# One accumulator in memory for the expert rows of a two-layer mixture-of-experts block, with the second layer's gate and residual folded into what is added

**Trace summary.** The page is one execution under the profiler, slowest core; times in us unless marked ns, Lnnn a source line. Parts: engine busy times, 40 slices in busy tenths (PEclk is TensorE's granted clock), DMA queues, the critical chain, the costliest instruction groups (busy, mean ns, idle before and its releaser), DMA issues.

```text
span 3347.2 us, 49808 instructions
## 1 busy us (share of the span) xinstructions
PE 3095.0 (92%) x14848; PEld 2212.1 (66%) x14848; DVE 1749.6 (52%) x2578; ACT 1366.1 (41%) x1975; POOL 613.9 (18%) x759
## 2 busy tenths in 40 slices
PE   6899999999998999999999599999998799999995
PEld 3467877899655776666666346877764577666663
DVE  1354471222263766666666436462425577666665
ACT  2253351112134555555555335352213455555553
POOL 0000310000052332222322000020004222222221
PEclk9999999999999999999999799999999899999997
DMA  6320113333418999999999510112333899999994
GB/s 250 107 89 8 54 46 107 132 128 130 143 60 329 352 364 350 346 356 358 356 355 337 188 52 1 36 53 80 94 129 135 317 360 345 341 355 349 338 342 137
DMA packets 223555, 703.58 MB, mean 210 GB/s; under 512 B 55650, under 2 KB 103940, under 8 KB 169268
## 3 DMA queue, kind: packets, MB, share of 16 engines
q1 hardware_dynamic: 174628, 596.20, 46.7%
q0 software_dynamic: 47376, 100.60, 12.4%
q10 hardware_dynamic: 1440, 5.24, 0.4%
HBM read 669.93 MB, written 98.31 MB: 230 GB/s over the span
## 4 chain that ended last, share of the span: by engine, by line
PE 63%; DMA 24%; DVE 6%; issue 2%; ACT 2%; POOL 1%; SPq 1%; POOLq 0%; ACTq 0%; DVEq 0%
DMA region_v<-in_w_exp_up 12%; DMA ring<-in_w_exp_up 9%; PE ps L817 6%; PE ps L824 6%; PE ps L826 6%; PE ps L825 6%; PE ps L898 5%; PE ps L846 5%; PE ps L869 4%; PE ps L1103 4%; PE ps L871 4%; PE ps L870 4%; PE ps L1008 3%; PE ps L1029 3%; DMA region_k<-in_w_exp_up 2%
## 5 line engine op out<-in xcount | busy, mean ns | idle before, releaser
L869 PE MATMUL ps<-region_h_split,region_q_split 128*128 128x512 f32 x846 | 349.4, 413 | 65.2 <-DVE ring_split L1536 25.6
L1974 POOL DMA_INDIRECT acc<-region_q,idx_out x141 | 226.3, 1605 | 949.6 <-DVE region_q L1569 814.2
L846 PEld LDWEIGHTS ps<-con,region_c 128*128 128x128 f32 x1686 | 225.7, 167 | 130.6 <-issue 81.0
L826 PE MATMUL ps<-region_x_split,ring_split 128*128 128x384 f32 (+2 forms) x800 | 282.3, 353 | 0.0
L1194 ACT ACTIVATE region_h<-ps 128x256 f32<-128x256 f32 x141 | 54.0, 383 | 558.2 <-PE ps L871 558.2
L846 PE MATMUL ps<-con,region_c 128*128 128x128 f32 x1686 | 252.5, 278 | 28.5 <-DMA region_c<-h_rows,idx_in 22.8
L1536 DVE TENSOR_TENSOR ring_split<-ring,region_h_split 128x1024 fp32r<-128x1024 f32 x210 | 244.4, 1219 | 28.0 <-ACT region_h_split L1171 27.8
L898 PE MATMUL ps<-ring,region_c 128*128 128x512 f32 x560 | 252.0, 593 | 1.0 <-DVE region_c L1548 1.0
L869 PEld LDWEIGHTS ps<-region_h_split,region_q_split 128*128 128x128 f32 x846 | 160.0, 189 | 114.3 <-DVE ring_split L1536 32.7
L1171 ACT ACTIVATE region_h_split<-ring 128x1024 fp32r<-128x1024 f32 x210 | 206.4, 1047 | 34.6 <-DMA ring<-in_w_exp_up 34.4
L870 PE MATMUL ps<-ring_split,region_q_split 128*128 128x512 f32 x560 | 219.2, 391 | 0.0
(11 more groups left out here) (324 smaller groups left out, 6792.6 us busy)
## 6 DMA issues: line engine op xcount, KB each, us to landing
ring<-in_w_exp_gate SPq DMA_DIRECT2D x70, 1024.0 KB, 9.1
ring<-in_w_exp_up SPq DMA_DIRECT2D x70, 1024.0 KB, 33.2
ring<-in_w_exp_down SPq DMA_DIRECT2D x70, 1024.0 KB, 32.7
ring<-in_w_mod SPq DMA_DIRECT2D x24, 2048.0 KB, 8.0
region_k<-in_w_exp_gate SPq DMA_DIRECT2D x36, 1024.0 KB, 8.7
region_k<-in_w_exp_up SPq DMA_DIRECT2D x36, 1024.0 KB, 33.7
region_k<-in_w_exp_down SPq DMA_DIRECT2D x36, 1024.0 KB, 32.1
region_v<-in_w_exp_gate SPq DMA_DIRECT2D x35, 1024.0 KB, 8.9
```

The costliest lines, as they stand in the source:

```text
L826: last = mm(o, wl, xh, start=False, stop=k == len(stationary) - 1)
L846: last = nc.tensor.transpose(ps[0:t.shape[1], at:at + t.shape[0]], t, ident[0:t.shape[0], 0:t.shape[0]])
L869: mm(m_gu[s], xT_hi[s][:, k, :], high, start=k == 0, stop=False)
L1974: pool.indirect_dma_start(ACC[s], bass.IndirectOffsetOnAxis(ap=idx_out[:, s:s + 1], axis=0), yb[:, s, :], None, bounds_check=TOK - 1, oob_ ...
```

**Old kernel.**

- median of three runs: 3352.76 us
- profiled execution, its own time: 3348.99 us
- its span: 3347.2 us
- TensorE busy: 3095.0 us (92%)
- VectorE busy: 1749.6 us (52%)
- ScalarE busy: 1366.1 us (41%)
- GpSimd busy: 613.9 us (18%)
- expert loop, first layer (1080 to 1860 us): TensorE busy, transfers' share: 743.45 of 780 us, 0.97
- expert loop, second layer (2640 to 3290 us): TensorE busy, transfers' share: 631.11 of 650 us, 0.94
- granted TensorE clock in both loops: 1.00

**Computes.**

```python
y = lax.map(expert_block, (row_tok.reshape(n_blocks, MOE_BLOCK), block_e)).reshape(n_rows, D)
routed = jnp.zeros((T + 1, D), h.dtype).at[row_tok].add(y * row_w[:, None])[:T]
shared = (jax.nn.silu(h @ w_sg) * (h @ w_su)) @ w_sd
return routed + shared
...
if last:
    x = x + gt2 * moe_ffn(f_lat, *moe_args).reshape(B, S, D)
else:
    ...
    x = x + gt2 * f_out[:B * S].reshape(B, S, D)
    xc = xc + cgt2 * f_out[B * S:].reshape(B, C, D)
return rmsnorm(x, g_final)
```

**Patch.** One accumulator replaces the two, in both layers. A scatter now waits for the scatter just before it. In the second layer ("folded") the accumulator is filled with the tokens plus the gated shared expert's rows, and every expert row is multiplied by the gate when it is evicted, so that the accumulator holds the layer's result. There VectorE evicts whole blocks (and the shared expert's tiles), and ScalarE takes over the eviction of the turned hidden rows; the gate row is made ahead of the loop. The meeting of the engines behind the loop is gone: the row loads wait for the counts of the scatters. The load of the final norm's gain comes behind the row loads.

```diff
+def folded(l):
+    return l == DEPTH - 1
...
-                add(kind, l, A[n], drain="dve" if kind == "sg" else "act", panel=("shgu" if kind == "sg" else "shd", l)
+                on = "dve" if kind == "sg" or kind == "sd" and folded(l) else "act"
...
-    ACC = [nc.dram_tensor(f"acc{i}", [TOK + P, D], F32, kind="Internal").ap() for i in range(2)]
+    ACC = nc.dram_tensor("acc", [TOK + P, D], F32, kind="Internal").ap()
...
-                loop_end(sp)
-                sp.wait_ge(loops_done, 5 * (l + 1))
+                sp.wait_ge(sl["scat0"], 16 * ((n_blocks + 1) // 2) + 16)
+                sp.wait_ge(sl["scat1"], 16 * (n_blocks // 2) + 16)
+                for i, t in enumerate(A):
+                    sp.dma_start(XT[:, t, :] if folded(l) else comb[i], ACC[t * P:t * P + P, :]).then_inc(s_comb[i], 16)
                 if l == DEPTH - 1:
                     sp.dma_start(BC["A2", 0], g_final.partition_broadcast(P)).then_inc(s_gfin, 16)
-                for i, t in enumerate(A):
-                    for a in range(2):
-                        sp.dma_start(comb[i][:, a, :], ACC[a][t * P:t * P + P, :]).then_inc(s_comb[i], 16)
...
+                def turned_hidden(s, n):
+                    act.wait_ge(sl["dn_done"], n)
+                    act.wait_ge(sl["hT_done"], n + 1)
+                    copy(hTb[:, s, :], m_h).then_inc(sl["hT_ev"], 1)
...
                                 dve.wait_ge(sl[f"scat{1 - s}"], 16 * (UNROLL // 2 * m + r // 2 + 1))
-                                vec.tensor_copy(yb[:, 1 - s, 512:1024], m_y[:, 512:1024]).then_inc(sl["y_b"], 1)
+                                if folded(l):
+                                    tt(yb[:, 1 - s, :], m_y, gate_rows, ALU.mult).then_inc(sl["y_b"], 1)
+                                else:
+                                    vec.tensor_copy(yb[:, 1 - s, 512:1024], m_y[:, 512:1024]).then_inc(sl["y_b"], 1)
...
-                    link(tt(a[:, 0, :], a[:, 0, :], a[:, 1, :], ALU.add))
-                    link(tt(a[:, 0, :], a[:, 0, :], BC["gt2", 0 if t >= CT else 1], ALU.mult))
-                    tt(XT[:, t, :], XT[:, t, :], a[:, 0, :], ALU.add).then_inc(combined, 1)
+                    if not folded(l):
+                        dve.wait_ge(s_comb[i], 16 * (l + 1))
+                        link(tt(comb[i], comb[i], BC["gt2", 0 if t >= CT else 1], ALU.mult))
+                        tt(XT[:, t, :], XT[:, t, :], comb[i], ALU.add).then_inc(combined, 1)
...
+                elif kind == "sd" and mine:
+                    link(tt(yb[:, n % 2, :], ps, gate_rows, ALU.mult))
+                    last = tt(yb[:, n % 2, :], yb[:, n % 2, :], XT[:, a[1], :], ALU.add)
...
-                    pool.dma_start(ACC[1][t * P:t * P + P, :].rearrange("p (a n) -> p a n", a=4), zr).then_inc(s_acc1, 16)
...
                     pool.wait_ge(sl["y_b"], k + 2)
+                    pool.wait_ge(sl[f"scat{1 - s}"], 16 * (other + 1))
                     pool.sem_inc(turns, 1)
-                    pool.indirect_dma_start(ACC[s], bass.IndirectOffsetOnAxis(ap=idx_out[:, s:s + 1], axis=0),
+                    pool.indirect_dma_start(ACC, bass.IndirectOffsetOnAxis(ap=idx_out[:, s:s + 1], axis=0),
```

More of the change, by code:

```diff
@@ L252, in shared @@
             for kind in kinds:
-                add(kind, l, A[n], drain="dve" if kind == "sg" else "act", panel=("shgu" if kind == "sg" else "shd", l)
-                    if kind != "sT" else None)
+                on = "dve" if kind == "sg" or kind == "sd" and folded(l) else "act"
+                add(kind, l, A[n], drain=on, panel=("shgu" if kind == "sg" else "shd", l) if kind != "sT" else None)
         def routed(kind, n):
@@ L277, in make_plan @@
         add("cnt", l, drain="dve", buf="E")
-        shared(0, ("sd",))
+        if not folded(l):
+            shared(0, ("sd",))
         shared(1, ("sT",))
+        if folded(l):
+            add("bc", l, "gt2", 0, drain="act")
         add("end", l, drain="dve", buf="E")
@@ L291, in make_plan @@
         add("moe", l)
-        for s in streams:
-            add("bc", l, "gt2", s, drain="act")
+        if not folded(l):
+            for s in streams:
+                add("bc", l, "gt2", s, drain="act")
         add("tail", l)
@@ L426, in build @@
         BC["gt2", 0], BC["gt2", 1] = BC["gt1", 0], BC["gt1", 1]
+        gate_rows = XA[:, 0:1024]
         fb = C[:, 0:2048].rearrange("p (a n) -> p a n", a=2)
@@ L449, in build @@
         wdn = [w[:, 4096:6144].rearrange("p (c n) -> p c n", c=2) for w in WSL]
-        comb = [w[:, 2048 * i:2048 * i + 2048].rearrange("p (a n) -> p a n", a=2) for w in WSL[0:2] for i in range(3)]
+        comb = [w[:, 1024 * i:1024 * i + 1024] for w in WSL[0:2] for i in range(3)]
         PS = stack.enter_context(nc.psum_tensor("ps", [P, 4096], F32))
@@ L484, in build @@
         cT_zero = sem("cT_zero")
-        s_row, s_hz, s_acc1, sink_neg = sem("s_row"), sem("s_hz"), sem("s_acc1"), sem("sink_neg")
+        s_row, s_hz, sink_neg = sem("s_row"), sem("s_hz"), sem("sink_neg")
         s_comb, combined, s_out = [sem(f"s_comb{i}") for i in range(NT)], sem("combined"), sem("s_out")
@@ L488, in build @@
         s_gfin, fin_ready = sem("s_gfin"), sem("fin_ready")
-        loops_done, layer_done = sem("loops_done"), sem("layer_done")
         L = [{n: sem(f"{n}_{l}") for n in ("wgu0", "wgu1", "wgu2", "wgu3", "wdn0", "wdn1", "wdn2", "wdn3",
@@ L635, in build @@
         block = stack.enter_context(nc.Block())
-        def loop_end(eng):
-            eng.drain().then_inc(loops_done, 1)
         @block.sync
@@ L893, in moe @@
                                 pe.wait_ge(sl["hT_ev"], n)
-                                pe.wait_ge(sl["y_a"], n)
+                                if not folded(l):
+                                    pe.wait_ge(sl["y_a"], n)
                                 pe.wait_ge(sl["y_b"], n)
@@ L1158, in _ @@
                     n_blocks = moe(a[0])
-                    loop_end(pe)
-                    for emptied in ("y_a", "y_b"):
+                    for emptied in ("y_b",) if folded(a[0]) else ("y_a", "y_b"):
                         pe.wait_ge(L[a[0]][emptied], n_blocks + 1)
@@ L1194, in silu @@
                     A_(s1[:, s, :], m_gu[s][:, 0:DE], ACT.Silu).then_inc(sl["silu_done"], 1)
-                act.sem_inc(sl["y_a"], 1)
+                def turned_hidden(s, n):
+                    act.wait_ge(sl["dn_done"], n)
+                    act.wait_ge(sl["hT_done"], n + 1)
+                    copy(hTb[:, s, :], m_h).then_inc(sl["hT_ev"], 1)
+                if not folded(l):
+                    act.sem_inc(sl["y_a"], 1)
                 tokens(0, 1)
@@ L1200, in moe @@
                 weights_of(1, 1, 0)
+                if folded(l):
+                    act.wait_ge(sl["hT_done"], 1)
+                    copy(hTb[:, 0, :], m_h).then_inc(sl["hT_ev"], 1)
                 with act.Fori(0, max_turns(l) // UNROLL) as m:
@@ L1209, in moe @@
                                 weights_of((r + 2) % UNROLL, m + (r + 2) // UNROLL + 1, n)
+                            if folded(l):
+                                with act.If(n < n_blocks):
+                                    turned_hidden(s, n)
+                                continue
                             with act.If(n <= n_blocks):
@@ L1358, in _ @@
                 elif kind == "bc":
-                    last = copy(BC[a[1], a[2]], ps)
+                    last = copy(gate_rows if a[1] == "gt2" and folded(l) else BC[a[1], a[2]], ps)
                 elif kind == "o":
@@ L1385, in _ @@
                     n = active(l).index(a[1])
-                    if n >= 2:
+                    if n >= 2 and mine:
                         act.wait_ge(s_sh[n % 2], store_no(l, n) - 16)
-                    copy(yb[:, n % 2, :], ps).then_inc(drained["act"], 1)
-                    act.wait_ge(drained["act"], job.count)
-                    act.dma_start(ACC[0][a[1] * P:a[1] * P + P, :], yb[:, n % 2, :]).then_inc(s_sh[n % 2], 16)
+                    if mine:
+                        copy(yb[:, n % 2, :], ps).then_inc(drained["act"], 1)
+                    after(act, "sd", l, a[1])
+                    act.dma_start(ACC[a[1] * P:a[1] * P + P, :], yb[:, n % 2, :]).then_inc(s_sh[n % 2], 16)
                 elif kind == "moe":
                     moe(l)
-                    loop_end(act)
                 elif kind == "tail":
@@ L1412, in _ @@
                         for i, t in enumerate(active(l)):
-                            act.wait_ge(combined, NT + i + 1)
+                            act.wait_ge(s_comb[i], 16 * (l + 1))
                             A_(junk, XT[:, t, :], ACT.Square, accum_out=ssq[:, t:t + 1]).then_inc(ssq_ready, 1)
@@ L1555, in moe @@
                 weights_of(1, 1)
-                turned_hidden(0, 0)
+                if not folded(l):
+                    turned_hidden(0, 0)
                 with dve.Fori(0, max_turns(l) // UNROLL) as m:
@@ L1568, in moe @@
```

(46 more changed lines are left out.)

**Outcome.** About level: a run takes 0.35% more time than it did.

The changed kernel took 3361.56 us (median of eight runs, 3358.12 to 3364.67) against 3350.14 us for the kernel before on the same chip (eight runs, 3346.0 to 3355.65): a ratio of 1.0035, 95% interval 1.0025 to 1.0045. It is slower by about 11 us.

| stretch | before, us | after, us | difference |
|---|---|---|---|
| start to the first scatter | 1070.8 | 1069.4 | -1.4 |
| first loop, first to last scatter (76) | 795.1 | 813.7 | +18.6 |
| last scatter to the next layer's transposes | 40.8 | 29.4 | -11.4 |
| transposes to the second loop's first scatter | 734.3 | 737.4 | +3.1 |
| second loop, first to last scatter (65) | 664.3 | 687.4 | +23.1 |

What follows compares the result with a forecast made beforehand. In the loops transfers and TensorE both run near full; behind them everything waits in a line. Terms -15 (behind second loop), -5 (behind first), +5 (loops) sum to -15, so 3338 us, range 3322 to 3366.

Steps and rivals of the forecast that it cites:

- The loops: Inside both expert loops: each scatter waits for the previous one to land, nearly fitting its 10.5 us period; +5 over 141 blocks.
- The prediction's way to the other side: Both loops: landing, wake-up and issue set every block's pace, 0.4 us over 141 blocks, +56 us, 3388 us; slower 0.20.
- Behind the second loop: After the second loop: drain dropped (-3.8), loads halved, fewer passes per tile, -14; serial last scatter +3; net -15 us.
- The 3 us set against it: Behind the second loop: the last scatter now waits for the one before it, +3 us.
- Behind the first loop: Up to the next layer's transposes: one VectorE pass, the drain and half the loads go, less 3 us for last scatter: -5.
- The stretch up to the second loop: The second layer's start: shared expert's passes on VectorE and less zeroing taken as even.
- the 20 us net that were forecast: The stretches behind both loops: -15 us behind the second and -5 us behind the first.

**Why the prediction was wrong.**

The forecast was 3338 us, 15 us faster; the kernel became slower by a ratio of 1.0035 (1.0025 to 1.0045), 3361.56 against 3350.14 us.

The main cause is the wait that one accumulator brings with it: each scatter has to wait until the scatter of the block before has landed. That wait alone, added to the kernel before and nothing else changed, took it from 3349.29 to 3386.95 us (ratio 1.0118, interval 1.0101 to 1.0135). Taken out of the second loop of the changed kernel alone (two accumulators there, of which only the first is read into the result), it brought the kernel to 3343.74 us, a ratio of 0.9979 (0.9968 to 0.9989) to the kernel before, and that loop from 687.4 to 667.2 us.

Point by point:

- **The loops, forecast +5 us, measured +41.7 us (18.6 and 23.1).** This is the step that failed. The prediction saw that a scatter takes 10.2 us to land and that one went out every 10.5 us, and called that "it nearly fits", because "the gather queued between them should keep the queue busy meanwhile"; it names no row of the kernel before for this overlap. The traces show otherwise. A scatter launched after the landing of the one before still lands 10.1 us (second loop) or 10.4 us (first loop) after its launch, in the median, so landing time and hand-over add up: in the middle of the second loop 10.05 + 0.93 us is 10.98 us in the mean, in the first loop 10.03 + 0.98 us is 11.01 us, and the scatters there go out 11.0 and 11.1 us apart. Interval minus landing time had looked like 0.3 us of room; the hand-over on GpSimd (wake-up, its own instructions, launch) is longer than that.
- **The 10.5 us were a mean over two stages.** In the first 20 blocks of a loop the kernel before took 10.2 us per block, with TensorE busy 204.0 of 205 us in the second loop; behind them expert weights set a pace of 10.7 to 10.9 us. The wait cost 18.0 us in the first 20 blocks of the first loop (205.4 to 223.4 us) and 22.3 us in those of the second (204.6 to 226.9 us), and 1.4 us in all the other blocks together, where the weights had taken nearly as long and the last scatters of a loop land faster. With the wait taken out of the second loop alone, its first 20 blocks took 205.2 us again.
- **The prediction's way to the other side**, 10.2 + 0.7 us as the pace of every block, was this mechanism and nearly this pace. Its size, +56 us and 3388 us, was a third too large, because it set that pace against the mean of 10.5 us in all 141 blocks.
- **How an engine off the path came to set the pace.** In GpSimd's program the gathers stand behind the scatter, so a waiting scatter holds them up, and the eviction of a block waits for the scatter two blocks back that used the same buffer. So TensorE's transposes waited 55.9 us for gathered rows in place of 22.8, and the weights, which TensorE had waited for behind the first 20 blocks (33.2 us from issue to landing, over the whole execution), had slack (13.3 us).
- **Behind the second loop, forecast -3.8 for the drain and -14 for shorter loads and fewer passes, measured -17.9 us from the last launch to the end.** Right in mechanism and size. The 3 us set against it, for the last scatter waiting for the one before, are inside the loop's time here: the last launch came at 3337.3, 0.85 us after the landing of the scatter before (3330.29 + 6.17).
- **Behind the first loop, forecast about -8 without that delay, measured -11.4 us.** The mechanism was right, the pace too slow: a tile took 2.84 us where 3.2 was estimated and 3.9 was the pace before.
- **The stretch up to the second loop, forecast even, measured +3.1 us**, and -1.4 us up to the first loop, in one execution of each kernel.
- **Eviction by VectorE alone in the second layer** was the rival cause. It is not it: without the wait, and with that eviction, the second loop took 667.2 us, 2.9 us more than the kernel before.

The gains were there: 29.3 us behind the loops, more than the 20 us net that were forecast. The loops took them back and 12 us more.

What stays open: why a scatter needs 10 us beside the weights. With half of the columns scattered in the second layer it still took 9.2 us, though the other transfers were faster beside it (350 against 338 GB/s), and at the end of each loop, where weight loads and gathers have ended, a whole one took 5 to 7 us. So what else is moved in the loop seems to make up a third to a half of it and its own bytes little; whether the gathers in the same queue or the weights in the other do so wasn't tried apart. The Trainium skill, "DMA: Bandwidth & Descriptors", section "Queues, rings and completion order", says that each DMA engine takes turns between the queues that have work for it. The 5 to 7 us without other transfers and 10 us with them agree with that, without proving it. That half-width run also lightened the transfers as a whole, and its loop (10.03 us per block, TensorE without a gap) can't be read as the price of the wait.

**What to carry to other kernels.**

Before a transfer is made to wait for the one before it, add the landing time under load and the hand-over on the issuing engine (here 10.05 and 0.93 us) and set the sum against the period at which the transfer goes out, stage by stage (here 10.2 us in the first 20 blocks of a loop, 10.7 to 10.9 us behind them). A landing time that just fits into the mean period does not fit. Two accumulators here bought overlap, not room, and what they cost was paid once per layer, while the wait is paid in every block in which nothing else is as slow. The Trainium skill ("DMA: Bandwidth & Descriptors", section "Rules for kernel authors") says that an accumulate reads its destination and writes it later, and asks for a wait on the earlier transfer where two meet in the same bytes. No run here leaves that wait out with one accumulator, so the way out is a second accumulator, not a missing wait. How much of the 8 us won without the wait in the second loop would be left once that loop's second accumulator is read into the result too, no run shows.

**What the runs showed of the hardware.**

Halving a scatter's bytes took only 0.9 us off its median landing time (10.1 to 9.2 us) while weights were being loaded. The last whole scatters of the loops, behind the end of weight loads and gathers, landed in 5.28 and 4.98 us. From the landing of one scatter to the launch of the next on GpSimd passed 0.93 us in the mean in the middle of the second loop, one piece of about 0.5 us in it almost every time.
